# Mixing stages in a new order, and four modulation chunks of layer 1 moved from the dense feed-forward into its mixing stage

### Which function is being tuned?

```python
for layer in range(2):
    mod = (silu(c) @ w_ada[layer] + b_ada[layer])      # (1024) @ (1024, 6144)
    sh_m, sc_m, g_m, sh_f, sc_f, g_f = split(mod, 6)
    h = x * (1 + sc_m) + sh_m
    proj = h @ w_in[layer]                             # 256 tokens, columns for all groups
    o_mla = _mla(...)      # latent attention, softmax
    o_swa = _swa(...)      # sliding window, softmax with sinks
    o_sb = _stick_breaking(...)  # log-sigmoids, reversed cumulative sum, exp
    o_df = _diff_attention(...)  # two softmax maps, then an RMS norm per head
    mix = concatenate([o_mla, o_swa, o_sb, o_df]) @ w_out[layer]
    x = layernorm(ALPHA * x + (1 + g_m) * mix)
    h = x * (1 + sc_f) + sh_f
    f = swiglu(h) if layer == 0 else top-2-of-8 experts(h)
    x = layernorm(ALPHA * x + (1 + g_f) * f)
```

### What does the change do?

In the mixing stages of both layers:

- the probabilities of the differential group are transposed in a step of their own (`turn_heads`), apart from their product with the values, and the stick-breaking scores come before the projection `swq`;
- ScalarE does Abs and Exp of both halves of the stick-breaking scores first and both Ln after them; the last Exp of each half (`weigh`) stands before the second differential value product instead of behind it;
- VectorE does the RMS norm of the differential group (add, reciprocal, scale) after the sliding-window softmax and around the latent group's, and the scaled output (`df_out`) is waited for only ahead of the output product that reads it;
- chunk 7 is made with 8 and 9 behind the latent group.

In layer 1, chunks 6 to 9 are now made in the mixing stage at the same places as in layer 0, where before they were made in the dense feed-forward of layer 0. On VectorE, chunks 7 to 9 come behind the four early splits.

```diff
-FFN_ADA = [(0, 10), (0, 11)] + [(1, c) for c in range(10)]
+LATE_ADA = (7, 8, 9)
+FFN_ADA = [(0, 10), (0, 11)] + [(1, c) for c in range(6)]
...
         win(l, "sbq", "sbk", "sbv", "swq", "swkv")
-        if l == 0:
-            ada(l, 6, 7)
+        ada(l, 6)
         s.extend(("wout", l, i) for i in WOUT_ORDER)
-        if l == 0:
-            ada(l, 8, 9)
+        ada(l, *LATE_ADA)
...
 # ScalarE
+                turned_heads(l, "df", 0)
+                half = lambda c: slice(1024 * c, 1024 * c + 1024)
+                for c in range(2):
+                    act.wait_ge(lg_full if c else lg_half, gcount(l, "sb") if c else hfcount(l, "sb"))
+                    then(A(sA[:, half(c)], lg[:, 2 * c:2 * c + 2, :].rearrange("p a b -> p (a b)"), ACT.Abs))
+                    then(A(sA[:, half(c)], sA[:, half(c)], ACT.Exp, scale=-1.0))
+                for c in range(2):
+                    A(sA[:, half(c)], sA[:, half(c)], ACT.Ln, bias=1.0).then_inc(sb_log, 1)
+                def weigh(c):
+                    act.wait_ge(sb_arg, 2 * l + c + 1)
+                    A(sA[:, half(c)], sA[:, half(c)], ACT.Exp).then_inc(ex_full if c else ex_half, 1)
                 copy_proj("swq")
                 av(l, "df", 0)
-                for c in range(2):
-                    ... Abs, Exp, Ln of half c
-                if l == 0:
-                    ada(0, 6)
+                turned_heads(l, "df", 1)
+                weigh(0)
                 b = take(("win", l, "swkv"))
...
+                weigh(1)
                 av(l, "df", 1)
                 b = take(("ssd", l))
                 A(tmp[:, 1, :], b, ACT.Copy, scale=1.0 / HD).then_inc(misc_free, 1)
-                if l == 0:
-                    ada(0, 7)
-                for c in range(2):
-                    act.wait_ge(sb_arg, 2 * l + c + 1)
-                    A(sA[:, cs], sA[:, cs], ACT.Exp).then_inc(ex_full if c else ex_half, 1)
-                act.wait_ge(dn_inv, l + 1)
-                A(tmp[:, 1, :], tmp[:, 1, :], ACT.Sqrt).then_inc(dn_rs, 1)
+                ada(l, 6)
                 av(l, "sb", 0)
                 av(l, "sb", 1)
                 exps_half(l, "sw", sinks=True)
                 av(l, "sw", 0)
                 av(l, "sw", 1)
+                act.wait_ge(dn_inv, l + 1)
+                A(tmp[:, 1, :], tmp[:, 1, :], ACT.Sqrt).then_inc(dn_rs, 1)
                 exps_half(l, "mla")
...
 # VectorE
                 meanwhile(6)
                 normalise(l, "df1", 5 * l + 2, neg_lam=nl)
-                meanwhile(7)
...
-                dve.wait_ge(misc_free, use_of[("ssd", l)] + 1)
-                then(V.tensor_scalar(tmp[:, 1, :], tmp[:, 1, :], RMS_EPS, None, ALU.add))
-                V.reciprocal(tmp[:, 1, :], tmp[:, 1, :]).then_inc(dn_inv, 1)
                 ... product of the stick-breaking weights with the mask
+                dve.wait_ge(pt_full, hcount(l, "df", 3))
+                ... softmax_half and normalise_half of "sw"
+                dve.wait_ge(misc_free, use_of[("ssd", l)] + 1)
+                then(V.tensor_scalar(tmp[:, 1, :], tmp[:, 1, :], RMS_EPS, None, ALU.add))
+                V.reciprocal(tmp[:, 1, :], tmp[:, 1, :]).then_inc(dn_inv, 1)
+                ... softmax_half of "mla"
                 dve.wait_ge(dn_rs, l + 1)
                 ... scaling of oT(6), oT(7), ins.then_inc(df_out, 1)
-                ... softmax_half and normalise_half of "sw", softmax_half of "mla"
                 for c in range(2):
                     normalise_half(l, "mla", c, 5 * l + 5)
-                meanwhile(8)
-                meanwhile(9)
                 if l:
                     for h in range(EARLY_SPLITS):
                         low(0, h)
+                for c in LATE_ADA:
+                    meanwhile(c)
...
 # TensorE
                 project(l, "sbv", TOKENS)
+                wait_probs(l, "df0")
+                turn_heads(l, "df", 0)
+                scores(l, "sb", proj["sbq"], proj["sbk"], HD, pair, pair)
                 project(l, "swq", FEATURES)
-                wait_probs(l, "df0")
-                apply(l, "df", 0, proj["dfv"], lambda h: HD * h)
-                scores(l, "sb", proj["sbq"], proj["sbk"], HD, pair, pair)
-                chunk(6)
+                values(l, "df", 0, proj["dfv"], lambda h: HD * h)
+                wait_probs(l, "df1")
+                turn_heads(l, "df", 1)
                 project(l, "swkv", [(True, 0, P), (False, P, P)])
-                wait_probs(l, "df1")
-                apply(l, "df", 1, proj["dfv"], lambda h: HD * h)
+                values(l, "df", 1, proj["dfv"], lambda h: HD * h)
                 ... the sum of squares ("ssd")
-                chunk(7)
+                chunk(6)
                 scores(l, "sw", proj["swq"], proj["swk"], HD, pair, pair)
...
                 copied(("av", l, "sw", 1))
-                pe.wait_ge(df_out, l + 1)
                 pe.wait_ge(lg_free, gcount(l, "mla"))
                 for n, i in enumerate(WOUT_ORDER[:-1]):
+                    if i == 3:
+                        pe.wait_ge(df_out, l + 1)
                     output(i)
                 for c in range(2):
                     wait_probs(l, "mla", c)
                     apply(l, "mla", c, vm, lambda h: HD * h)
-                chunk(8)
-                chunk(9)
+                for c in LATE_ADA:
+                    chunk(c)
                 copied(("av", l, "mla", 1))
                 output(WOUT_ORDER[-1])
```

More of the change, by code:

```diff
@@ L241, in misc_order @@
         m(("av", l, "mla", 0), ("av", l, "mla", 1))
-        if l == 0:
-            ada(0, 8, 9)
+        ada(l, *LATE_ADA)
         xt(l, "f")
@@ L817, in heads, with turned_heads, av @@
                 A(ptS[:, u % 4, :], tp[:, u % 2, :], ACT.Copy).then_inc(pt_free, 1)
-            def av(l, grp, c):
+            def turned_heads(l, grp, c):
                 heads(l, grp, 2 * c)
                 heads(l, grp, 2 * c + 1)
+            def av(l, grp, c):
+                if grp != "df":
+                    turned_heads(l, grp, c)
                 b = take(("av", l, grp, c))
@@ L968, in _ @@
                 A(tmp[:, 1, :], b, ACT.Copy, scale=1.0 / HD).then_inc(misc_free, 1)
-                if l == 0:
-                    ada(0, 7)
-                for c in range(2):
-                    cs = slice(1024 * c, 1024 * c + 1024)
-                    act.wait_ge(sb_arg, 2 * l + c + 1)
-                    A(sA[:, cs], sA[:, cs], ACT.Exp).then_inc(ex_full if c else ex_half, 1)
-                act.wait_ge(dn_inv, l + 1)
-                A(tmp[:, 1, :], tmp[:, 1, :], ACT.Sqrt).then_inc(dn_rs, 1)
+                ada(l, 6)
                 av(l, "sb", 0)
@@ L987, in _ @@
                 av(l, "mla", 1)
-                if l == 0:
-                    ada(0, 8)
-                    ada(0, 9)
                 def root(part, tiles=range(NT), ll=l):
@@ L1021, in _ @@
                         f_high(h)
+                    for c in LATE_ADA:
+                        ada(0, c)
                     root(0, [0])
@@ L1024, in _ @@
                 else:
+                    for c in LATE_ADA:
+                        ada(1, c)
                     root(0, [0])
@@ L1464, in meanwhile @@
                 def meanwhile(c):
-                    if l == 0:
-                        ada(0, c)
+                    ada(l, c)
                 softmax_head(l, "df0", sc_df, df_biases(0))
@@ L1503, in _ @@
                     V.tensor_tensor(s3, s3, bf, ALU.mult).then_inc(probs if c else probs_half, 1)
+                dve.wait_ge(pt_full, hcount(l, "df", 3))
+                for c in range(2):
+                    softmax_half(l, "sw", c, HD ** -0.5, bias_sw[:, 2 * c:2 * c + 2, :], sinks=True)
+                for c in range(2):
+                    normalise_half(l, "sw", c, 5 * l + 4, sinks=True)
+                dve.wait_ge(misc_free, use_of[("ssd", l)] + 1)
+                then(V.tensor_scalar(tmp[:, 1, :], tmp[:, 1, :], RMS_EPS, None, ALU.add))
+                V.reciprocal(tmp[:, 1, :], tmp[:, 1, :]).then_inc(dn_inv, 1)
+                dve.wait_ge(pt_full, hcount(l, "sb", 3))
+                for c in range(2):
+                    softmax_half(l, "mla", c, (HD + ROPE) ** -0.5, mask[:].unsqueeze(1).to_broadcast([P, 2, 512]))
                 dve.wait_ge(dn_rs, l + 1)
@@ L1508, in _ @@
                 ins.then_inc(df_out, 1)
-                dve.wait_ge(pt_full, hcount(l, "df", 3))
-                for c in range(2):
-                    softmax_half(l, "sw", c, HD ** -0.5, bias_sw[:, 2 * c:2 * c + 2, :], sinks=True)
[L1513 to L1517, removed]
                 for c in range(2):
                     normalise_half(l, "mla", c, 5 * l + 5)
-                meanwhile(8)
-                meanwhile(9)
                 if l:
@@ L1863, in scores, with turn_heads @@
                 ins.then_inc(lg_full, 1)
-            def apply(l, grp, c, v, v_col):
+            def turn_heads(l, grp, c):
                 for h in (2 * c, 2 * c + 1):
```

(4 more changed lines are left out.)

### What does the profiler show before the change?

One profiled execution on the slowest core, in us unless ns is written; L12 is line 12 of the kernel. 1 busy time (PEld: TensorE's weight loads), 2 busy tenths in 40 slices (PEclk: granted clock), 3 DMA queues, 4 the chain that ended last, 5 costly groups with the idle time before them and its releaser, 6 DMA issues.

```text
span 1393.9 us, 19026 instructions
## 1 busy us (share of the span) xinstructions
PE 1311.7 (94%) x6550; PEld 1058.9 (76%) x6551; DVE 1136.0 (81%) x1338; ACT 867.7 (62%) x1231; POOL 55.9 (4%) x81
## 2 busy tenths in 40 slices
PE   5998889999998988899999999999999999999995
PEld 3677548999876864477888888888888888888773
DVE  6778758888964747479989888898898889888996
ACT  2425644444443266376877877877878778778773
POOL 0410010000000000000000000000000000000100
PEclk9999799999999988999999999999999999999998
DMA  9995258998872620469999999999999999999960
GB/s 345 327 363 199 71 191 301 313 319 320 305 268 93 237 95 31 153 215 329 367 389 382 379 382 367 378 374 371 377 368 371 384 356 381 381 366 379 387 240 32
DMA packets 208253, 414.13 MB, mean 297 GB/s; under 512 B 10872, under 2 KB 68632, under 8 KB 208192
## 3 DMA queue, kind: packets, MB, share of 16 engines
q1 hardware_dynamic: 200848, 391.93, 78.5%
q0 software_dynamic: 6336, 20.26, 4.2%
q10 hardware_dynamic: 1008, 1.13, 0.3%
HBM read 407.52 MB, written 7.88 MB: 298 GB/s over the span
## 4 chain that ended last, share of the span: by engine, by line
PE 78%; DVE 9%; ACT 5%; DMA 3%; POOL 2%; issue 1%; SPq 1%; DVEq 0%; ACTq 0%
PE lg L2138 11%; PE lg L2140 10%; PE lg L2139 10%; PE misc L2139 6%; PE misc L2138 6%; PE misc L2140 6%; PE misc L1834 4%; PE lg L2050 3%; PE lg L1914 3%; DVE w_lo L1327 3%; PE lg L1913 3%; PE lg L1915 3%; PE misc L1886 2%; PE misc L1839 2%; PE lg L1929 1%
## 5 line engine op out<-in xcount | busy, mean ns | idle before, releaser
L1327 DVE TENSOR_TENSOR w_lo<-ring,w_hi 128x1024 fp32r<-128x1024 f32 x528 | 616.7, 1220 | 62.4 <-ACT w_hi L890 62.1
L890 ACT ACTIVATE w_hi<-ring 128x1024 fp32r<-128x1024 f32 x528 | 526.6, 1061 | 26.8 <-PE lg L2140 13.8
L2138 PE MATMUL lg<-w_hi,h_hi 128*128 128x512 f32 (+1 forms) x768 | 292.2, 381 | 5.2 <-DVE w_lo L1327 4.5
L2140 PE MATMUL lg<-w_hi,h_lo 128*128 128x512 f32 (+1 forms) x768 | 288.0, 375 | 0.0
L2139 PE MATMUL lg<-w_lo,h_hi 128*128 128x512 f32 (+1 forms) x768 | 287.5, 374 | 0.0
L2138 PEld LDWEIGHTS lg<-w_hi,h_hi 128*128 128x128 f32 x768 | 144.9, 189 | 34.9 <-DVE w_lo L1327 4.5
L2140 PEld LDWEIGHTS lg<-w_hi,h_lo 128*128 128x128 f32 x768 | 144.6, 188 | 28.6
L2139 PEld LDWEIGHTS lg<-w_lo,h_hi 128*128 128x128 f32 x768 | 144.6, 188 | 26.1
L2138 PE MATMUL misc<-w_hi,a_hi 128*128 128x512 f32 x352 | 141.5, 402 | 0.0
L2139 PE MATMUL misc<-w_lo,a_hi 128*128 128x512 f32 x352 | 139.4, 396 | 0.0
L2140 PE MATMUL misc<-w_hi,a_lo 128*128 128x512 f32 x352 | 138.6, 394 | 0.0
(11 more groups left out here) (358 smaller groups left out, 1675.2 us busy)
## 6 DMA issues: line engine op xcount, KB each, us to landing
ring<-in_moe_w_gate SPq DMA_DIRECT2D x88, 1024.0 KB, 6.4
ring<-in_moe_w_up SPq DMA_DIRECT2D x88, 1024.0 KB, 6.6
ring<-in_moe_w_down SPq DMA_DIRECT2D x88, 1024.0 KB, 5.5
ring<-in_w_ada SPq DMA_DIRECT2D x48, 1024.0 KB, 7.7
ring<-in_w_in SPq DMA_DIRECT2D x18, 1024.0 KB, 10.3
ring<-in_ffn_w_gate SPq DMA_DIRECT2D x11, 1024.0 KB, 6.3
ring<-in_ffn_w_up SPq DMA_DIRECT2D x11, 1024.0 KB, 6.6
ring<-in_ffn_w_down SPq DMA_DIRECT2D x11, 1024.0 KB, 5.6
```

What stands on the lines that cost most here:

```text
L890: A(w_hi[:, h % SPLITS, :], half_slot(ring, h), ACT.Copy).then_inc(hi_ready, 1)
L1327: V.tensor_tensor(half_slot(w_lo, h), half_slot(ring, h), w_hi[:, h % SPLITS, :].bitcast(F32), ALU.subtract).then_inc(lo_ready, 1)
L2138: mm(out_, hi, wh[:, c0:c0 + n], start=first, stop=False)
L2140: ins = mm(out_, lo, wh[:, c0:c0 + n], start=False, stop=last)
```

### How long did it take before?

| what | us |
| --- | --- |
| time, median of 3 runs (1391.59 to 1397.47) | 1395.68 |
| profiled execution, its own time | 1396.06 |
| its span in the trace | 1393.9 |
| TensorE busy in the span | 1311.7 (94%) |
| VectorE busy | 1136.0 (81%) |
| ScalarE busy | 867.7 (62%) |
| `w_ada` item, issue to landing (median) | 7.7 |
| expert gate item, issue to landing (median) | 6.4 |

### What was predicted before the run?

Mixing stages were taken as one chain through all engines, the dense feed-forward as limited by TensorE. Terms -3 - 4.5 + 6.5 gave about 1 us less: 1394.5 us, range 1387 to 1401.

### Faster or slower?

Change in run time: +0.83%.

| | us |
| --- | --- |
| changed kernel, median of 4 runs (1404.78 to 1407.96) | 1406.91 |
| kernel before, median of 4 runs (1391.59 to 1397.47) | 1395.54 |
| ratio, 95% interval | 1.0083 [1.0062, 1.0104] |
| profiled execution, its own time | 1407.22 |
| its span in the trace | 1405.3 |

A forecast was written before the change was run, and what follows sets the result against it.

The forecast's parts named there:

- layer 1's late sums: Layer 1's mixing: chunks 7 to 9 summed late, normalisation beginning near 580 instead of 573; loss 6.5 us.
- VectorE's sums end before TensorE needs them: Layer 0's mixing: VectorE finishes summing the late chunks before TensorE wants them; no loss counted for it.
- The gain of 4.5 us: Layer 0's mixing: output products start about 5 us sooner, third late chunk costs TensorE 1 us; gain 4.5 us.
- a late expert item: Layer 1's mixing: first expert's halves 2 and 3 land near 555, splits end near 558 instead of 555.3.
- The forecast's own 24 operations at 0.79 us: Layer 1's mixing: VectorE's sums after the splits, 24 operations spaced 0.79 us, together 18 us, to 576.
- Dense feed-forward, expected to gain 3 us: Dense feed-forward: four chunks leave; TensorE's four products of 0.79 us each were on the path; gain 3 us.
- The new order, expected to start layer 0's output products 5 us sooner and layer 1's 1 us: Both mixing stages: reordering brings output products forward, about 5 us in layer 0, only 1 us in layer 1.
- some 8 were forecast: Layer 0's mixing: stick-breaking value products come some 8 us forward through earlier start and earlier last exponentials.
- as forecast (nearly 4): Layer 0's mixing: the 3.4 us reciprocal ahead of the latent group's softmax stays on the chain, taking back nearly 4.
- one switch less was forecast: Layer 0's mixing: stick-breaking needs one function switch of ScalarE less; no separate size given.
- Expert stage unchanged: Expert stage: no change, as its ring refills before it needs the eleventh item.
- The way to slower that the prediction held strongest: Expert stage: ring filled with summed chunks delivers first expert's weights late, atop longer VectorE tail; slower overall: chance 0.13.

### Why was the prediction wrong?

The forecast was 1394.5 us, a gain of about 1 us. The kernel took 1406.9, 11.4 more than before. The main cause of the miss is a wait for one of the two accumulators in layer 0's mixing, which left VectorE idle for 12.38 us with work in hand; moving the one TensorE product that ends this wait gave back 7.8 us. The other loss, layer 1's late sums, had been forecast in kind and nearly in size.

- **The main cause, and the step that failed: "VectorE's sums end before TensorE needs them" in layer 0.** By the operations alone that would have held: a chunk takes VectorE 6.0 us, so three, begun at 165.0, would have ended near 183, and TensorE came for them at 188.3. What the step left out are the buffers. There are two accumulators; the third chunk in a row can't start before TensorE has consumed the first, and TensorE's product of the first stands behind three output products (48 multiplications) and the latent group's values. VectorE idled 12.38 us with its data there, the third sum ended at 195.4, TensorE waited 5.35 us for it, and layer 0's mixing took 5.4 us more where 4.5 less was forecast: 10 of the 12 us missed. With only TensorE's product of chunk 7 moved between the output products the kernel took 1399.1 us instead of 1406.9. In the old order only two chunks came in a row there, and the same rule cost nothing. The gain of 4.5 us was too large besides: in the three kernels with that product moved, layer 0's mixing took 105.1 us on average instead of 107.1 before the change, in part because the output products ran slower at first (last section).
- **Layer 1, where the same three chunks were expected to lose 6.5 us behind a late expert item, lost 8.5.** The mechanism was right: an expert item behind the first output product in the ring (VectorE idle 7.26 us for it), splits after it, then 18.1 us of sums, from 559.7 to 577.8. (The forecast's own 24 operations at 0.79 us would make 19; the first of each eight is the shorter one, 0.49 us.) Mis-sized was the end: from the last sum to the normalisation 5.7 us passed and not 4, as TensorE's work there was slow after its wait (last section). Two more misses nearly cancelled, which is luck: the output products began 3.6 us sooner and not 1, but the first 16 of their 48 multiplications took 8.8 us at a low clock, so the ring slot came free about when forecast. With layer 1's four chunks put back into the dense feed-forward the kernel took 1396.7 us instead of 1406.9. But the ring wait was not the only one in its place: with the sums before the splits it was gone and the kernel took 1406.6 us, as the accumulators then held the third sum for 12.61 us. Only with chunk 7's product moved as well in both layers did it take 1389.2 us. Two things were not tried: another order of the ring, by which the splits could go first without a wait, and moving chunk 7's product in layer 1 without the sums; of the latter nothing is to be expected from the trace, where the third sum starts at 571.8 without idle time.
- **Dense feed-forward, expected to gain 3 us: right**, 3.5 us. The gain is about what TensorE's four products take (0.79 us each); the 24 us of VectorE's sums were worth nothing there.
- **The new order, expected to start layer 0's output products 5 us sooner and layer 1's 1 us: 5.2 and 3.6.** They began 71.6 us instead of 76.8 after VectorE's first read of the differential scores in layer 0, and 131.2 instead of 134.7 after the start of the normalisation ahead of layer 1's mixing. The steps behind the 5 us: the stick-breaking value products came 5.7 and 6.3 us forward where some 8 were forecast; TensorE had ended the sliding-window ones behind them 9.0 us sooner, and its wait for `lg`, behind the reciprocal of 3.35 us on VectorE, took back 3.8 of these, as forecast (nearly 4). Of ScalarE's function, one switch less was forecast; the traces show four loads instead of six in each mixing stage, 1.28 us each. The Trainium skill's page "ScalarE: Activation LUTs", section "What ACT_TABLE_LOAD costs", states about 1283 ns for a load; the trace agrees. That the earlier start comes from the order is not shown, however: up to the output products TensorE idled as long as before (12.6 us against 12.1 in layer 0, 17.1 against 18.0 in layer 1), and what shrank was its busy time, at a granted clock of 0.93 instead of 0.84 and 0.97 instead of 0.94. Whether the new order raised the clock there stays open, as there is one trace of the kernel before. With TensorE's product of chunk 7 moved in layer 0 and layer 1's chunks back in the dense feed-forward, the new order took 1391.5 us, ratio 0.9978 [0.9964, 0.9993] to the kernel before.
- **Expert stage unchanged: nearly so**, 821.8 instead of 820.7 us from the last mixing stage to the end, in single traces that spread from 818.8 to 822.0. The way to slower that the prediction held strongest, expert weights arriving late on top of VectorE's longer tail, is thus worth about 1 us at most in these traces.

The two losses are thus layer 0's accumulator wait, 7.8 us, and layer 1's late sums, 9.9 us (1399.1 to 1389.2, with the accumulators freed); with both removed the kernel took 1389.2 us, 6 to 7 us less than the one before the change. The two sizes depend on what else is in place: with layer 1's chunks in the dense feed-forward, moving chunk 7's product in layer 0 brought only about 4.5 us (estimated from the ratios 1.0010 and 0.9978).

### What carries over to other kernels?

When work is gathered into one place, count its buffers and not only its operations: with n buffers the (n+1)th piece waits for the consumer of the first, and where that consumer stands in its own program decides. Lay the consumer's call next to where the piece is ready, even in the middle of other work; here 0.95 us of small products between two large ones was worth 7.8 us. And when one wait is removed, look for the next that ends at the same time: removing the ring's wait alone gave nothing.

### What did the runs show of the hardware?

Behind its waits of 4.28 and 5.35 us TensorE worked at a lower granted clock. In the new order it idles 4.28 us ahead of the output products (for `lg` to be read by the latent group's softmax), where before it idled 0.47 and 0.76 us. TensorE in windows of 5 us: window, length, busy (instructions), granted clock, DMA share, GB/s. First the kernel before, whose output products start at 165.40:

```profile
165.00:170.00 5.00, 4.60 (x11) 1.00 0.00 0
```

Then the changed kernel, where they start at 160.17:

```profile
160.00:165.00 5.00, 4.83 (x8) 0.66 0.00 0
165.00:170.00 5.00, 5.00 (x13) 1.00 0.00 0
```

In the first 5 us of output products the changed kernel was granted 0.66 of the clock and ran 8 multiplications where a window at 1.00 holds 13. All 48 took 22.54 us instead of 20.87, and up to 23.8 us in the other kernels with this order: 1.7 to 2.9 us of the earlier start were handed back. After the wait of 5.35 us for chunk 9 it is the same: the eight small multiplications of one chunk took 1.84 us there, in a stretch (195 to 200) granted 0.50, and 0.95 us where they stood between output products (TensorE's timeline of the kernel with chunk 7's product moved in layer 0):

```profile
161.82 16.61 PE L2063 MATMUL lg<-ring,arena 128*128 128x512 f32 x32 [4.27 <-issue]
178.27 0.95 PE L1800 MATMUL misc<-cst,ada_acc 128*128 128x1 f32 x8
```

The two lengths are nearly in the ratio of TensorE's two levels, 1.2 and 2.4 GHz. The Trainium skill's page "TensorE: Matmul & The Clock Gate", section "Part 1: The HAM clock gate", states that the array is throttled to half rate by default and that activity releases the throttle. By that rule waits such as these two are paid twice, once as idle time and once as slower work behind them, and these rows agree.
